# The chunk mask of an attention as four contraction rows of its score matmul

**Trace summary.** The page is one execution under the profiler, slowest core; times in us unless marked ns, Lnnn a source line. Parts: engine busy times, 40 slices in busy tenths (PEclk is TensorE's granted clock), DMA queues, the critical chain, the costliest instruction groups (busy, mean ns, idle before and its releaser), DMA issues.

```text
span 3233.4 us, 46986 instructions; the slowest of 8 cores (3211.7 to 3233.4 us)
## 1 busy us (share of the span) xinstructions
PE 2888.8 (89%) x13016; PEld 1284.0 (40%) x13016; DVE 1531.9 (47%) x2268; ACT 1836.5 (57%) x2996; POOL 270.3 (8%) x389
## 2 busy tenths in 40 slices
PE   3878999998999999965798999999999999999997
PEld 1323444443434343422343444444444444444443
DVE  3313565655565646475255643545425425424542
ACT  1213575757575757564665547467476587588321
POOL 1100202020202021213000000000000000000000
PEclk8999999999999999967898999999999999999998
DMA  9996665656565757423353553634624524423664
GB/s 192 231 208 183 170 189 168 188 159 189 156 198 155 209 155 202 141 74 104 94 161 95 165 179 104 205 107 128 208 78 136 176 70 135 154 67 101 194 207 144
DMA packets 179829, 499.38 MB, mean 154 GB/s; under 512 B 22880, under 2 KB 23392, under 8 KB 178656
## 3 DMA queue, kind: packets, MB, share of 16 engines
q1 hardware_dynamic: 158160, 412.73, 41.5%
q0 software_dynamic: 21424, 83.64, 12.2%
HBM read 449.36 MB, written 108.27 MB: 172 GB/s over the span
## 4 chain that ended last, share of the span: by engine, by line
PE 59%; DVE 12%; DMA 11%; ACT 8%; issue 7%; SPq 1%; POOL 1%; DVEq 0%; ACTq 0%; POOLq 0%
PE ps L968 19%; PE ps L983 16%; PE ps L948 7%; PE ps L936 7%; PE ps L993 5%; DMA AR<-gu1b 3%; PE ps L1046 2%; DVE AR L1451 2%; DMA AR<-h 1%; DMA gu1b<-AR 1%; DMA AR<-gu2b 1%; DVE AR L1454 1%; DVE AR L1591 1%; PE ps L924 1%; ACT L1286 1%
## 5 line engine op out<-in xcount | busy, mean ns | idle before, releaser
L968 PE MATMUL ps<-AR 128*128 128x512 bf16 x5632 | 1370.1, 386 | 158.1 <-ACT AR L1286 47.6
L968 PEld LDWEIGHTS ps<-AR 128*128 128x128 bf16 x5632 | 556.1, 100 | 837.8 <-issue 243.1
L1156 ACT ACTIVATE AR<-ps 128x512 bf16<-128x512 f32 (+3 forms) x1152 | 625.8, 565 | 244.7 <-PE ps L936 112.4
L983 PE MATMUL ps<-AR 128*128 128x512 bf16 x2816 | 726.9, 381 | 20.8 <-DMA AR<-dn 9.2
L936 PE MATMUL ps<-AR 96*128 96x512 bf16 (+3 forms) x1152 | 424.4, 368 | 48.7 <-ACT AR L1156 44.6
L948 PE MATMUL ps<-AR 128*96 128x512 bf16 (+3 forms) x1152 | 432.6, 376 | 3.0 <-DVE AR L1594 3.0
L983 PEld LDWEIGHTS ps<-AR 128*128 128x128 bf16 x2816 | 277.9, 99 | 334.2 <-issue 36.3
L1655 DVE SCALAR_TENSOR_TENSOR AR<-AR,ps 128x512 f32<-128x512 f32 x176 | 120.7, 686 | 417.7 <-ACT AR L1343 416.6
L1618 DVE TENSOR_TENSOR AR<-AR,ps 128x512 bf16<-128x512 f32 x176 | 120.6, 686 | 415.2 <-PE ps L968 228.1
L1591 DVE RECIPROCAL AR<-ps 32x512 f32<-32x512 f32 x52 | 174.4, 3354 | 263.2 <-PE ps L948 262.4
L1286 ACT ACTIVATE AR<-ps 128x512 f32<-128x512 f32 x176 | 104.8, 596 | 257.6 <-PE ps L968 256.8
(11 more groups left out here) (135 smaller groups left out, 2290.3 us busy)
## 6 DMA issues: line engine op xcount, KB each, us to landing
AR<-gu2b SPq DMA_DIRECT2D x176, 512.0 KB, 3.9
AR<-gu1b SPq DMA_DIRECT2D x154, 512.0 KB, 5.8
AR<-dn2b SPq DMA_DIRECT2D x128, 352.0 KB, 3.1
AR<-dn1b SPq DMA_DIRECT2D x112, 352.0 KB, 3.5
h<-AR SPq DMA_DIRECT2D x128, 256.0 KB, 3.8
AR<-h SPq DMA_DIRECT2D x128, 256.0 KB, 4.3
AR<-xT SPq DMA_DIRECT2D x120, 256.0 KB, 6.7
AR<-woutb SPq DMA_DIRECT2D x32, 512.0 KB, 4.4
```

The lines of the kernel that those rows point to most:

```text
L968: ins = e.matmul(ps, lhsT=Wv[:, o:o + 128], rhs=XN[kc], start=kc == 0, stop=kc == 7)
L983: ins = e.matmul(ps, lhsT=Wv[:, o:o + 128], rhs=HID[j], start=j == 0, stop=j == 21)
L1156: e.activation(out=pt(a, t)[:, qlo:T], in_=ps[:, qlo:T], func=AF.Exp, scale=SCALE).then_inc(s_p, 1)
```

**Starting point.**

- time, median: 3228.97 us
- profiled execution's own time: 3235.07 us
- its span, slowest core: 3233.4 us (cores 3211.7 to 3233.4 us)
- TensorE matmul busy: 2888.8 us, 89%
- TensorE weight load busy: 1284.0 us, 40%
- ScalarE busy: 1836.5 us, 57%
- VectorE busy: 1531.9 us, 47%
- GpSimd busy: 270.3 us, 8%
- mean granted TensorE clock: 0.958 to 0.962

**Task.**

```python
CHUNK = 64
key_chunk = jnp.arange(s) // CHUNK
...
sc = (jnp.einsum('bqhd,bkhd->bhqk', qn, k_nope)
      + jnp.einsum('bqhd,bkd->bhqk', qp, k_pe)).astype(jnp.float32) * scale
q_chunk = (blk * Q_BLOCK + jnp.arange(Q_BLOCK)) // CHUNK
mask = key_chunk[None, :] <= q_chunk[:, None]
sc = jnp.where(mask[None, None], sc, -1e30)
p = jax.nn.softmax(sc, axis=-1).astype(v.dtype)
return jnp.einsum('bhqk,bkhd->bqhd', p, v)
```

**Modification.** A diagonal score contracts over 100 rows instead of 96. In rows 96 to 99 of the keys stands `later`, 1.0 for the later 64 keys of diagonal block j in row j; in rows 96 to 99 of the queries stands `barred`, -30000 for the first 64 queries of block j in row j, otherwise 0. The second matmul into the same PSUM bank, of one contraction row, goes, as do its two constants. `later` is loaded into the keys' tile of each query tile (8 times), `barred` into the queries' tile 0 and the one that tiles 1 to 7 share (twice); both are float32 in device memory, bf16 on chip, 4 partitions of 4096 elements. The reciprocals' scratch, which lay in rows 96 to 127 of the queries' tile, moves: for tile 0 to the addresses 10240 and 47104 of the arena, for the others to the key tile of block 0.

```diff
+    later = dram_in("later", [4, 4096])
+    barred = dram_in("barred", [4, 4096])
...
-        MA = sb("MA", [1, 128], BF16)
-        MB = sb("MB", [1, 64], BF16)
...
         def rec(a, h):
 
-            return f32((ATT1 if a else ATT0) + 2048 + 1024 * (h % 2), T)[96:128, :]
+            return f32(KVP[0] + 1024 * (h % 2) if a else (10240, 47104)[h % 2], T)[96:128, :]
...
                     e.dma_start(out=KT[a][64:96, :, :], in_=KRd[a, :, :].unsqueeze(1).broadcast_to([32, 8, T])).then_inc(d_kv[a % 2], 16)
+                    e.dma_start(out=KT[a][96:100, :, :], in_=later[:, :].rearrange("p (h t) -> p h t", h=8)).then_inc(d_kv[a % 2], 16)
...
+                def bar_queries(a):
+
+                    e.dma_start(out=qt(a)[96:100, :, :], in_=barred[:, :].rearrange("p (h t) -> p h t", h=8)).then_inc(d_bar, 16)
...
                         load_queries(0, 0)
                         load_queries(0, 4)
+                        bar_queries(0)
                         load_yl(0)
...
                         load_queries(1, 0)
                         load_queries(1, 4)
+                        bar_queries(1)
...
                     if t == 0:
-                        e.wait_ge(d_kv[a % 2], 48 * (a // 2 + 1))
-                    ins = e.matmul(ps[:, qlo:T], lhsT=KT[kc // 4][0:96, h, (kc % 4) * 128:(kc % 4) * 128 + 128], rhs=qt(a)[0:96, h, qlo:T], start=True, stop=not diag)
-                    if diag:
-                        ins = e.matmul(ps[:, qlo:qlo + 64], lhsT=MA[0:1, :], rhs=MB[0:1, :], start=False, stop=True)
-                    ins.then_inc(s_s, 1)
+                        e.wait_ge(d_kv[a % 2], 64 * (a // 2 + 1))
+                        if a < 2:
+                            e.wait_ge(d_bar, 16 * (a + 1))
+                    rows = 100 if diag else 96
+                    e.matmul(ps[:, qlo:T], lhsT=KT[kc // 4][0:rows, h, (kc % 4) * 128:(kc % 4) * 128 + 128], rhs=qt(a)[0:rows, h, qlo:T], start=True, stop=True).then_inc(s_s, 1)
...
-                    e.memset(MA[0:1, 0:64], 0.0)
-                    e.memset(MA[0:1, 64:128], 1.0)
-                    e.memset(MB[0:1, :], -30000.0)
...
+    later = np.zeros((4, 8, 4, 128), f32)
+    barred = np.zeros((4, 8, 4, 128), f32)
+    for j in range(4):
+        later[j, :, j, 64:128] = 1.0
+        barred[j, :, j, 0:64] = -30000.0
```

More of the change, by code:

```diff
@@ L449, in build @@
         d_q = sems("d_q", 2)
+        d_bar = sem("d_bar")
         d_yl = sem("d_yl")
@@ L1766, in pack_weights @@
     out["bdw"] = np.ascontiguousarray(bd.reshape(128, 1024))
+    later = np.zeros((4, 8, 4, 128), f32)
[3 more added lines that the diff above has]
+        barred[j, :, j, 0:64] = -30000.0
+    out["later"] = later.reshape(4, 4096)
+    out["barred"] = barred.reshape(4, 4096)
     return out
```

**Forecast.** The prediction took TensorE to bound the kernel where attention is woven into the second feed-forward half, ScalarE next. From 3229 us it took 50 for tiles 1 to 7 and 4 for tile 0, added 2 for loads: 3177 us, range 3162 to 3206.

**Effect.** New time over old: 0.9874, so faster.

Median 3210.8 us against 3235.94 us for the kernel before (all executions of both kernels beside each other). Some executions of either kernel ran with one die at a lower granted clock, and the medians hold them; the ratio leaves them out: **0.9874, 95% interval 0.9829 to 0.9918**, which is 3188 us on the base of the 3229 us of before. The profiled execution took 3195.74 us with a span of 3194.2 us on the slowest core (cores 3162.7 to 3194.2 us, granted clock 0.955 to 0.960).

What follows compares the result with a forecast made beforehand.

Steps and rivals of the forecast that it cites:

- its weights were not loaded ahead: Mask matmul in attention: it starts 0.32 us after a score that otherwise gives way after 0.22 us.
- 0.27 us for a mask: Diagonal score to next feed-forward matmul: 0.70 us with a mask, 0.43 without; 224 masks in tiles 1 to 7, 60 us at most.
- The share of 85%: Tiles 1 to 7: about 50 of 60 us kept, because TensorE in places waits for an exponential and would wait longer.
- The masks of the first tile: Tile 0's attention, a stretch full of waits: its 32 masks were counted as a 4 us gain.
- The small loads: Ten small loads with a cast: the first load of query rows, landing behind the queries, should add about 2 us.
- TensorE's wait of 3.9 us for queries: Existing TensorE wait for queries, behind which the first load of query rows was said to land.
- the rows for the keys are loaded long ahead: Small loads for the keys: issued long ahead, with no time counted for them in the sum.
- strongest counter-case: 96 to 100 rows and back holds up weight loads, keeping 0.27 us; loads delay 14 us: 3243 us, no separate chance given.
- no change beyond 2%: Whole kernel: time within 2% of before, chance 0.82; faster by over 2% 0.14, slower by over 2% 0.04.

**Why the prediction was mostly right, and where it was not.**

**The main cause of the measured outcome.** The change takes out 256 matmuls of one contraction row and 64 columns. In the stretch where TensorE sets the pace there are 224 of them, and each held TensorE up for 0.257 us (0.694 us from a diagonal score to the next feed-forward matmul before, 0.437 us after), 57.6 us together. With the mask matmul alone taken out and nothing in its place (the hidden keys then count), that stretch was 47.0 us shorter and the kernel's time 0.9858 of before (0.9834 to 0.9883); with the whole change it was 44.1 us shorter and the ratio 0.9874 (0.9829 to 0.9918). So the removed matmul explains the gain. The new rows and their loads take a little of it back: 3 us by these two stretches, 4 to 6 us by the kernel with the loads alone, told below.

**Why such a small matmul cost so much.** The prediction said that its weights were not loaded ahead, which was right, and gave no reason. The late weights of the mask are also less than half of the cost, as the matmul behind the mask was held up too. What decides is the number of the mask's rows, not the second matmul into the bank or its 64 columns. With the mask matmul kept in its place but spread over 128 rows, the mask cost 0.043 us instead of 0.257 us and the kernel came to 0.9872 of before (0.9852 to 0.9891), as much as the whole change. With 64 rows it took 3226.7 us and the mask started 0.31 us after a 512-column score, as with one row; with 65 rows 3187.8 us and 0.22 us (one execution each). With 1 and 64 rows the mask's weight load waits until the 96-row score ahead of it has streamed; with 65 and 128 it runs under it. The value matmul behind the mask is held up too: it starts 0.128 us after a one-row mask and 0.032 us after a 128-row mask. Of the 0.214 us between the two, 0.094 us lie before the mask and 0.120 us behind it, so what costs is the change from many rows to few and the change back. Why the step lies between 64 and 65 rows, the runs do not show.

By the Trainium skill, "TensorE: Matmul & The Clock Gate", section "LDWEIGHTS (loading the stationary operand)", a weight load's length follows its columns and not its contraction rows; the traces agree (91 ns for one row, 99 ns for 128, with 128 columns each). In "The mechanism", in its part on packing, the same page of the Trainium skill says that a weight load is pulled ahead of matmuls in flight when its row group does not conflict with theirs or when it goes to the background weight buffer, and further down that it overlaps with them only when the row groups differ. The traces here agree with the first and not with the second: at the full clock loads of 65, 96, 100 and 128 rows start within 0.01 us of the start of a matmul that uses the same rows, and the loads of 1 and 64 rows are the ones held back. The measurement decides.

**The size of the gain.** The prediction took 0.27 us for a mask and 60 us for 224 of them, from two distances read off the timeline, and expected 85% to last, 50 us. Measured are 0.257 us and 57.6 us, and of these 47 us (82%) lasted when only the masks went. The share of 85% was a guess that came out close; the reason given for the loss holds: TensorE's waits over 0.05 us in that stretch rose from 99.3 to 110.6 us. Most of this rise is waits for the exponential, which on the eight cores took 29.3 to 30.9 us before and 36.5 to 37.2 us with the masks taken out. That those 11 us would turn into gain if ScalarE were faster was not tried.

**The masks of the first tile.** The prediction counted 4 us for the 32 masks of tile 0, whose attention has no feed-forward matmuls around it. In the changed kernel none of it showed: that step changed by +0.2 us on average (-3.0 to +5.6 us on single cores). With the masks alone taken out it became 2.7 us shorter, on each of the six cores (0.9 to 4.1 us). On core 1 the waits of scores for exponentials there went from 15.3 us (7 times) to 18.5 us (8 times) with the masks alone taken out and to 19.5 us (9 times) in the changed kernel, so TensorE, ahead of ScalarE, waited for longer. What takes back the rest in the changed kernel was not found: with only the loads added to the kernel before, this step took 0.4 us less.

**The small loads: the term that missed.** The prediction put 2 us on the first load of query rows and read TensorE's wait of 3.9 us for queries as that of tile 0. It was the wrong load: that wait is at 1544.9 us, the first score of tile 1, and tile 0's rows are waited for nowhere. It also said that the rows for the keys are loaded long ahead; for tile 1 they are loaded in the same burst. Timeline of GpSimd and TensorE there, core 1, before the change and after:

```profile
1544.91 0.38 PE L936 MATMUL ps<-AR 96*128 96x512 bf16 x1 [3.88 <-DMA AR<-QTd]
```

```profile
1526.09 0.55 POOL L829 DMA_DIRECT2D AR<-later  x1
...
1527.40 1.37 POOL L836 DMA_DIRECT2D AR<-QTd  x2
...
1528.76 0.53 POOL L840 DMA_DIRECT2D AR<-barred  x1
...
1541.95 0.58 PE L947 MATMUL ps<-AR 96*128 96x512 bf16 x1 [9.41 <-DMA AR<-barred]
...
1546.60 0.63 PE L947 MATMUL ps<-AR 100*128 100x512 bf16 x1
```

The query rows for tiles 1 to 7 are issued behind two loads of queries in a burst of loads of keys, values and queries; they land after 13.1 us, the queries after 11.8 us. On the eight cores the wait was 3.2 to 5.3 us before and is 8.5 to 10.9 us now. With the loads alone added to the kernel before, it took 1.0013 of the time (1.0000 to 1.0027), about 4 us, and the average over the eight cores, in the executions that the ratio uses, rose from 3218.6 to 3224.9 us (the moved scratch of the reciprocals is in this kernel too). With that one load issued over 100 us earlier in the changed kernel, the wait was 4.9 to 6.0 us, though no gain in the total time showed (0.9872 and 0.9874 of before). So the term was 4 us by the slowest core and 6 us by the average, and not 2.

The wait also stands earlier than it has to: the first score of tile 1 contracts over 96 rows and does not need the new ones, and the first score of 100 rows started 4.65 us after it. Placed before that score, the wait would be nearly or wholly covered; this is an estimate from that distance and was not tried.

**The way it could have ended on the other side.** The prediction's strongest counter-case was that going from 96 to 100 rows and back would hold up weight loads as the one-row matmul did. It did not: it was 0.219 us from a 100-row score of 512 columns to the value matmul, as from a 96-row one. The prediction set this case aside because 96-row scores and 128-row values already alternated without a gap, and that was sound: 100 rows lie on the cheap side of the step between 64 and 65.

**The sum.** Predicted were 50 + 4 - 2 = 52 us, 3177 us, and no change beyond 2% as the likeliest case. By the ratio it is 41 us, 3188 us. Averages over the eight cores, in the executions that the ratios use, are less noisy than the slowest core and account for it: 3218.6 us before, 3170.2 us with the masks alone taken out (48 us less, where the prediction had 50 + 4 = 54), 3224.9 us with the loads alone added (6 us more, where it had 2), and 3176.8 us for the changed kernel, 42 us less (measured at another time than the other three). So some 6 of the missing 11 us are masks that bought less than was counted, tile 0's among them, and some 4 are the loads. The interval of the ratio, 14 us to either side, is wider than each of these. Nor is which core comes last a fixed thing: in the two profiles the slowest core lay 9.5 us over the mean of the eight before and 18.7 us after.

**What to carry to other kernels.**

A tiny matmul between large ones is priced by the distance between the starts around it, never by its columns or its own record. If its contraction has 64 rows or fewer (here 1 and 64) between matmuls of more (here 96 to 128), look for idle time of weight loading before it and for a late start of the matmul behind it; spreading the same sum over more than 64 rows (here 65 or 128) took away 0.214 of 0.257 us without touching the large matmuls or adding a load, and folding it into spare rows of the neighbour took away the rest. The two ways came out the same here (0.9872 and 0.9874 of before). New rows that must be loaded belong ahead of the burst that the first use waits for, not behind it (here that took some 4 us off the wait, though it did not show in the total time), and the wait for them belongs before the first instruction that reads them (not tried here).

**What the runs showed of the hardware that I had not expected.**

- A weight load of 1 or 64 rows and 128 columns started only 0.31 us after the start of a 512-column score of 96 rows; one of 65 or 128 rows ran under the score, and its matmul started after 0.22 us. The whole kernel moved by 39 us (3226.69 to 3187.79 us, one execution each) between 64 and 65 rows of a matmul that it runs 256 times.
- The load's length hardly depends on the rows: 91, 93, 99 and 99 ns for 1, 64, 65 and 128 rows.
- The change back to many rows costs as well: the value matmul of 128 rows starts 0.128 us after a one-row mask and 0.032 us after a 128-row mask, and the feed-forward matmul behind it follows after 0.253 and 0.229 us (0.218 us without a mask).
- A 64-column matmul over 128 rows costs 0.043 us in the stream at the full clock.
